# Gather in rows with transposes, input projection weights in whole-row pieces, down weights with two neighbouring rows per partition

## The diff under test

The gather makes rows (slots on partitions, 512 features per matmul), which ScalarE copies to SBUF (`copy_rows`), TensorE transposes (`x_transposes`) and ScalarE copies again (`copy_x`). The input projection's weights land in 8 pieces of 128 whole rows, and the first four column blocks are summed in four banks piece by piece as they land; the small vectors are issued by ScalarE at its start, not by SyncE, and the loads of the caches, the router and the rest on GpSimd's queue wait for the last piece. A piece of the down weights puts two neighbouring rows on a partition, and the activations are transposed with a stride of two to match.

```diff
@@ -137,6 +137,7 @@
 
         y_sb = [regA[:, 2048:2560], regA[:, 5120:5632]]
 
+        xg = x_row[:, 2, :]
         xn_row = regA[:, 10416:10416 + NT * D].rearrange("p (i n) -> p i n", i=NT)
 
         def chosen(n0, n):
@@ -188,7 +189,7 @@
             sem, ("const_landed", "vrows_landed", "gmix_landed", "kcache_landed", "vcache_landed",
                   "gatew_landed", "misc_landed", "wout_landed", "gffn_landed"))
         s_x = [sem(f"x_landed{i}") for i in range(NT)]
-        s_win = [sem(f"win_landed{j}") for j in range(7)]
+        s_win = [sem(f"win_landed{k}") for k in range(KT)]
         s_slot = [sem(f"slot_landed{j}") for j in range(SLOTS)]
         s_bgu = [sem(f"gu_bias_landed{j}") for j in range(2)]
         s_extra = [sem(f"extra_landed{j}") for j in range(EXTRA)]
@@ -205,7 +206,8 @@
         s_kout, s_tok, s_stout = map(sem, ("kv_stored", "tokens_and_bias_landed", "states_stored"))
         m_used, m_gu, m_g, m_sig, m_act, m_atr, m_aT, m_ysb, m_xg, m_xT = map(
             sem, ("slot_used", "gateup_done", "g_done", "sigmoid_done", "act_done", "act_transposed", "actT_copied",
-                  "y_copied", "x_gathered", "xT_copied"))
+                  "y_copied", "rows_gathered", "xT_copied"))
+        m_xr, m_xtr = map(sem, ("rows_copied", "rows_transposed"))
         m_ix, m_idx, m_gated, m_oh, m_pl, m_add, m_up, s_out = map(
             sem, ("slots_summed", "slots_known", "gates_placed", "pair_chosen",
                   "results_placed", "results_added", "up_done", "outputs_stored"))
@@ -217,7 +219,7 @@
         bgu_v = a["b_gate_up"].rearrange("l e (h n c) -> n (l e h) c", h=2, n=2)
 
 
-        PBANK = [n % 2 for n in range(11)] + [0, 6, 7]
+        PBANK = [4, 5, 6, 7] + [n % 2 for n in range(4, 11)] + [0, 6, 7]
 
         block = ctx.enter_context(nc.Block())
 
@@ -240,30 +242,15 @@
             sp.dma_start(con[:, :], a["const"][:, :]).then_inc(s_con, 16)
 
 
-            for j, c0 in enumerate((0, 256, 512, 768, 1024, 1280, 1536)):
-                if j == 2:
-                    r = v1
-                    for r0, n, src in ((R_CONV, 24, a["state_conv"][0].rearrange("b j c -> (b j) c")),
-                                       (R_H0, NS, a["state_h"][0]), (R_CW, 4, a["conv_w"][0]), (R_CB, 1, a["conv_b"]),
-                                       (R_BA, 1, a["b_lru_a"].rearrange("l n c -> l (n c)")),
-                                       (R_BX, 1, a["b_lru_x"].rearrange("l n c -> l (n c)")),
-                                       (R_LAM, 1, a["lru_lambda"]), (R_GR, 1, a["g_rnn_out"])):
-                        sp.dma_start(r[r0:r0 + n, :], src).then_inc(s_vrow, 16)
-                    for g in range(2):
-                        sp.dma_start(r[R_GA:R_GA + 1, :].rearrange("p (c g d) -> p g c d", g=2, d=HD)[:, g],
-                                     a["g_attn_out"].rearrange("l (g c d) -> l g c d", g=2, d=HD)[:, g]
-                                     ).then_inc(s_vrow, 16)
-                        for n, w in enumerate((a["g_q_norm"], a["g_k_norm"])):
-                            sp.dma_start(v2[n:n + 1, 64 * g:64 * g + 64], w).then_inc(s_vrow, 16)
-                sp.dma_start(w_in[:, :, c0:c0 + 256],
-                             a["w_in"][0, :, c0:c0 + 256].rearrange("(k p) n -> p k n", p=P)).then_inc(s_win[j], 16)
+            for k in range(KT):
+                sp.dma_start(w_in[:, k, :], a["w_in"][0, P * k:P * k + P, :]).then_inc(s_win[k], 16)
 
             def load_slot(s, e, odd=False):
                 if s < KT:
                     sp.dma_start(ring[:, s, :], w_gu[bass.ds(e * D + s * P, P), :]).then_inc(s_slot[s], 16)
                 else:
                     dst, landed = (extra[s - KT], s_extra[s - KT]) if odd else (ring[:, s, :], s_slot[s])
-                    src = w_dn[bass.ds(e * FF + (s - KT) * 2 * P, 2 * P), :].rearrange("(t p) n -> p t n", p=P)
+                    src = w_dn[bass.ds(e * FF + (s - KT) * 2 * P, 2 * P), :].rearrange("(p t) n -> p t n", p=P)
                     sp.dma_start(dst.rearrange("p (t n) -> p t n", t=2), src).then_inc(landed, 16)
 
             for s in range(KT):
@@ -353,6 +340,7 @@
                 for j in range(2):
                     pool.dma_start(bd[64 * j:64 * j + 64, n, :, 64 * j:64 * j + 64],
                                    w[0].rearrange("(c j) i o -> j i c o", j=2)[j]).then_inc(s_bd, 16)
+            pool.wait_ge(s_win[KT - 1], 16)
             pool.dma_start(kc[:, :, :], a["cache_k"][0].rearrange("b w k d -> w b (k d)")).then_inc(s_kc, 16)
             pool.dma_start(vc[:, :, :], a["cache_v"][0].rearrange("b w k d -> w b (k d)")).then_inc(s_vc, 16)
             pool.dma_start(wr[:, :, :], a["w_router"][0].rearrange("(k p) n -> p k n", p=P)).then_inc(s_misc, 16)
@@ -401,6 +389,17 @@
                 act.wait_ge(s, n)
 
             act.dma_start(g_bc, a["g_mix_norm"].to_broadcast([P, D])).then_inc(s_gm, 16)
+            for r0, n, src in ((R_CONV, 24, a["state_conv"][0].rearrange("b j c -> (b j) c")),
+                               (R_H0, NS, a["state_h"][0]), (R_CW, 4, a["conv_w"][0]), (R_CB, 1, a["conv_b"]),
+                               (R_BA, 1, a["b_lru_a"].rearrange("l n c -> l (n c)")),
+                               (R_BX, 1, a["b_lru_x"].rearrange("l n c -> l (n c)")),
+                               (R_LAM, 1, a["lru_lambda"]), (R_GR, 1, a["g_rnn_out"])):
+                act.dma_start(v1[r0:r0 + n, :], src).then_inc(s_vrow, 16)
+            for g in range(2):
+                act.dma_start(v1[R_GA:R_GA + 1, :].rearrange("p (c g d) -> p g c d", g=2, d=HD)[:, g],
+                              a["g_attn_out"].rearrange("l (g c d) -> l g c d", g=2, d=HD)[:, g]).then_inc(s_vrow, 16)
+                for n, w in enumerate((a["g_q_norm"], a["g_k_norm"])):
+                    act.dma_start(v2[n:n + 1, 64 * g:64 * g + 64], w).then_inc(s_vrow, 16)
 
             def square_x(i):
                 act.wait_ge(s_x[i], 16)
@@ -445,8 +444,8 @@
             evacuate(1)
 
             act.wait_ge(S["vec_tr"], 1)
-            then(act.activation(vec[:, :, :], ps[:, 6, 0:NC * N_VROWS].rearrange("p (c r) -> p c r", c=NC), ACT.Copy))
-            then(act.activation(vgq[:, :], ps[:, 6, 200:202], ACT.Copy), "vec_cp")
+            then(act.activation(vec[:, :, :], ps[:, 2, 0:NC * N_VROWS].rearrange("p (c r) -> p c r", c=NC), ACT.Copy))
+            then(act.activation(vgq[:, :], ps[:, 2, 200:202], ACT.Copy), "vec_cp")
             evacuate(2)
             act.wait_ge(S["lamabs"], 1)
             then(act.activation(small[:, 20:24], small[:, 16:20], ACT.Exp, scale=-1.0), "lamexp")
@@ -587,10 +586,14 @@
             exp_top(2)
 
 
+            def copy_rows(g, half):
+                act.wait_ge(m_xg, 2 * g + (half + 1))
+                act.activation(xg[:, 512 * half:512 * half + 512], ps[:, 5 * half, :], ACT.Copy).then_inc(m_xr, 1)
+
             def copy_x(g, half):
-                act.wait_ge(m_xg, 2 * g + (half + 1))
+                act.wait_ge(m_xtr, 2 * g + (half + 1))
                 act.activation(xT[:, 4 * half:4 * half + 4, :],
-                               ps[:, 5 * half, :].rearrange("p (k t) -> p k t", k=4), ACT.Copy).then_inc(m_xT, 1)
+                               ps[:, 7 - half, :].rearrange("p (k t) -> p k t", k=4), ACT.Copy).then_inc(m_xT, 1)
 
             def sigmoid(q):
                 act.wait_ge(m_g, q + 1)
@@ -614,18 +617,22 @@
                 if biases:
                     bias_gu(1, p * 2 + 3)
                 if ahead:
-                    copy_x(p + 1, 0)
+                    copy_rows(p + 1, 0)
+                    copy_rows(p + 1, 1)
                 copy_act(p * 2 + 1)
                 if ahead:
+                    copy_x(p + 1, 0)
                     copy_x(p + 1, 1)
 
             act.wait_ge(S["outp"], 4)
             bias_gu(0, 0)
             bias_gu(1, 1)
+            copy_rows(0, 0)
+            copy_rows(0, 1)
             copy_x(0, 0)
             copy_x(0, 1)
             act.wait_ge(S["gt_tr"], 1)
-            act.activation(gateT, ps[0:E, 7, 0:T], ACT.Copy).then_inc(S["gt_cp"], 1)
+            act.activation(gateT, ps[0:E, 3, 0:T], ACT.Copy).then_inc(S["gt_cp"], 1)
             with act.Fori(0, PAIRS - 1) as p:
                 pair(p, True, True)
             act.wait_ge(S["ovd"], 1)
@@ -636,6 +643,8 @@
                     for odd in range(2):
                         e = act.value_load(ovi[0:1, bass.ds(m * 2 + 1 + odd, 1)], min_val=0, max_val=E - 1)
                         bias_gu(odd, e)
+                    copy_rows(m + PAIRS, 0)
+                    copy_rows(m + PAIRS, 1)
                     copy_x(m + PAIRS, 0)
                     copy_x(m + PAIRS, 1)
                     pair(m + PAIRS, False, False)
@@ -1106,9 +1115,7 @@
 
 
             def project(n):
-                if n % 2 == 0:
-                    pe.wait_ge(s_win[n // 2], 16)
-                if 2 <= n <= 10:
+                if 6 <= n <= 10:
                     pe.wait_ge(S["proj_cp"], n - 1)
```

(54 more changed lines are left out.)

## The computation

```python
h = rmsnorm(x, g_mix_norm)
proj = h @ w_in                        # 1024 -> 1792: q | k | v | rnn x | rnn gate
attn = window_attention(...)           # window 128, sinks, rotary, qk-norm
rnn = gelu(yr) * rglru(causal_conv(xr))
x = x + concat(rmsnorm(attn), rmsnorm(rnn)) @ w_out
xn = rmsnorm(x, g_ffn_norm)
gates, experts = top4_softmax(xn @ w_router + b_router)      # 32 experts
for e in experts:                                             # per block of tokens
    hh = xb @ w_gate_up[e] + b_gate_up[e]                     # 1024 -> 2048
    g, up = min(hh[:, 0::2], 7), clip(hh[:, 1::2], -7, 7)
    y = ((up + 1) * (g * sigmoid(1.702 * g))) @ w_down[e] + b_down[e]   # 1024 -> 1024
x = x + sum(gate * y)
```

## The kernel as it stood

| | before |
|---|---|
| time, median of 3 | 1170.35 us (1166.92 to 1174.64) |
| time of the profiled execution | 1175.08 us |
| its span in the profile | 1173.2 us |
| TensorE matmul busy (PE) | 1113.7 us, 95% |
| VectorE busy (DVE) | 338.4 us, 29% |
| ScalarE busy (ACT) | 139.0 us, 12% |
| bytes moved, mean rate | 422.02 MB, 360 GB/s |
| mean granted TensorE clock | 0.951 |

### Profiler output for the unedited kernel

The page is one execution under the profiler, slowest core; times in us unless marked ns, Lnnn a source line. Parts: engine busy times, 40 slices in busy tenths (PEclk is TensorE's granted clock), DMA queues, the critical chain, the costliest instruction groups (busy, mean ns, idle before and its releaser), DMA issues.

```text
span 1173.2 us, 14003 instructions
## 1 busy us (share of the span) xinstructions
PE 1113.7 (95%) x5258; PEld 499.6 (43%) x5258; DVE 338.4 (29%) x666; ACT 139.0 (12%) x246; POOL 17.9 (2%) x37
## 2 busy tenths in 40 slices
PE   3979889999999999999999999999999999999996
PEld 2866447343434343434343434343343434353432
DVE  2385458212121212131312121312203131313132
ACT  2317321010101010101010100001000101010000
POOL 5000000000000000000000000000000000000000
PEclk9998895799999999999999999999979999979998
DMA  8923134799999999999999999999999999999990
GB/s 250 384 83 86 78 117 182 290 409 399 417 422 418 423 417 423 418 422 418 422 418 422 419 422 418 421 419 421 419 421 419 421 420 421 420 393 421 369 390 38
DMA packets 82860, 422.02 MB, mean 360 GB/s; under 512 B 7353, under 2 KB 14745, under 8 KB 50054
## 3 DMA queue, kind: packets, MB, share of 16 engines
q1 hardware_dynamic: 81262, 418.19, 88.0%
q0 software_dynamic: 1136, 2.71, 0.7%
q10 hardware_dynamic: 440, 0.83, 0.2%
HBM read 420.43 MB, written 2.33 MB: 360 GB/s over the span
## 4 chain that ended last, share of the span: by engine, by line
PE 74%; DMA 15%; SPq 4%; DVE 4%; ACT 2%; issue 1%; DVEq 0%; ACTq 0%
PE ps L1377 28%; PE ps L1405 16%; DMA ring<-in_w_gate_up_dram 13%; PE ps L1357 13%; PE ps L1419 4%; SPq L263 3%; PE ps L1118 3%; PE ps L1251 3%; PE ps L1385 2%; DMA regA<-in_w_in_dram 2%; PE ps L1093 2%; PE ps L1366 1%; ACT ring L491 1%; DVE regC L715 1%; PE ps L1413 1%
## 5 line engine op out<-in xcount | busy, mean ns | idle before, releaser
L1377 PE MATMUL ps<-ring,regA 128*64 128x512 f32 x2048 | 451.4, 596 | 7.2 <-DMA ring<-in_w_gate_up_dram 7.1
L1377 PEld LDWEIGHTS ps<-ring,regA 128*64 128x64 f32 x2048 | 147.2, 138 | 305.2 <-issue 279.9
L1357 PE MATMUL ps<-regA 128*128 128x128 f32 (+1 forms) x768 | 151.5, 330 | 0.0
L1043 DVE TENSOR_SCALAR regA<-ps 128x512 f32<-128x512 f32 x32 | 22.1, 692 | 416.8 <-PE ps L1385 416.8
L1357 PEld LDWEIGHTS ps<-regA 128*128 128x128 f32 (+1 forms) x768 | 116.1, 207 | 43.0 <-issue 20.0
L1405 PE MATMUL ps<-ring,regA 128*64 128x512 f32 x512 | 115.1, 603 | 0.2
L597 ACT ACTIVATE regA<-regA 128x512 f32<-128x512 f32 x32 | 20.1, 630 | 726.6 <-DVE regA L1043 726.6
L1057 DVE COPY regA<-ps 64x512 f32<-64x512 f32 x64 | 44.1, 688 | 199.3 <-PE ps L1405 198.3
L1405 PEld LDWEIGHTS ps<-ring,regA 128*64 128x64 f32 x512 | 36.7, 138 | 78.5 <-issue 77.7
L1419 PE MATMUL ps<-regA 128*128 128x512 f32 (+1 forms) x136 | 68.4, 628 | 0.0
L1118 PE MATMUL ps<-hT_t,regA 128*128 128x264 f32 x224 | 53.7, 400 | 3.5 <-DMA regA<-in_w_in_dram 3.5
(11 more groups left out here) (263 smaller groups left out, 606.9 us busy)
## 6 DMA issues: line engine op xcount, KB each, us to landing
ring<-in_w_gate_up_dram SPq DMA_DIRECT2D x256, 1024.0 KB, 19.8
ring<-in_w_down_dram SPq DMA_DIRECT2D x64, 1024.0 KB, 18.1
regA<-in_w_down_dram SPq DMA_DIRECT2D x16, 1024.0 KB, 13.7
regC<-in_w_down_dram SPq DMA_DIRECT2D x16, 1024.0 KB, 15.1
regD<-in_w_down_dram SPq DMA_DIRECT2D x16, 1024.0 KB, 15.9
hT_t<-in_w_down_dram SPq DMA_DIRECT2D x16, 1024.0 KB, 16.6
regA<-in_w_in_dram SPq DMA_DIRECT2D x7, 1024.0 KB, 12.0
regA<-in_w_out_dram SPq DMA_DIRECT2D x2, 1024.0 KB, 9.8
```

The lines of the kernel that those rows point to most:

```text
L1043: dve.tensor_scalar(g_sb, gu[:, 0::2], LIMIT, None, ALU.min).then_inc(m_g, 1)
L1357: mm = pe.matmul(ps[:, 5 * half, P * (kt % 4):P * (kt % 4) + P], xn_row[r, i, P * kt:P * kt + P], oneh[r, i, :], start=(i == 0), stop=(i = ...
L1377: mm = pe.matmul(ps[64 * h:64 * h + 64, 1 + n, :], xT[:, kt, 64 * odd:64 * odd + 64], ring[:, kt, 1024 * h + 512 * n:1024 * h + 512 * n + ...
```

## Measured

The edit hardly moved the run time (-0.37%).

| | before | after |
|---|---|---|
| time, median | 1167.73 us (1164.84 to 1175.04, 16 runs) | 1165.32 us (1162.98 to 1167.81, 16 runs) |
| ratio after to before | | 0.9963, 95% interval 0.9945 to 0.9981 |
| time of the profiled execution, its span | 1175.08, 1173.2 us | 1164.59, 1162.8 us |
| TensorE matmul busy | 1113.7 us | 1082.5 us |
| ScalarE busy | 139.0 us | 158.0 us |

The change makes the kernel faster by 0.4%: 2.4 us between the medians, 4.3 us by the ratio, where 11 were forecast. The two profiled spans differ by 10.4 us, much more than the medians: the kernel before spreads over 10 us from run to run, and its profiled run lies at the slow end. A difference of these two traces is therefore read stretch by stretch and not as a whole.

A forecast was written before the change was run, and what follows sets the result against it. Bound by a dependent chain, mostly TensorE, up to about 200 us, then from about 260 us by streaming expert weights. Projection 5, down weights 1, early pairs 2, last pair 2, first gather 1: 11 us, so 1159 us, range 1145 to 1171.

The forecast's parts named there:

- The first gather: The gather ahead of the first expert, made in rows: claimed to save 1 us.
- ScalarE's copies: Risk, outside the sum: row copies ahead of the activation copy delay the chain; with two other delays some 15 us, giving 1185 us.
- The input projection: Start of the kernel, weights landing as whole rows: claimed to save 5 us and shift the whole stream.
- the 3.55 us of waiting for the first strip: TensorE's wait between the end of the first transposes and the projection, about 22.5 to 26.0 us: claimed to go.
- the transposes ahead of it: Transposes before the projection: a start with fewer small packets may bring them 1 or 2 us forward.
- the issues ahead of the squares: Risk, outside the sum: fourteen small loads on ScalarE delay the chain; with two other delays some 15 us, giving 1185 us.
- The down weights: Expert weight stream, packets of 8 KB instead of 4 KB for a third of the bytes: 1 us, wide margin.
- "no sign": Expert weight stream: no sign seen that it runs slower while down weights are in flight, hence only 1 us.
- The gather of each pair: Each expert pair on TensorE: 6.7 us with rows and transposes in place of 8.3, so 1.6 us less.
- the 2 us put on the last pair: Last pair with a gather, which is in the chain: the lighter gather claimed to save 2 us.
- it only lengthens waits in the pairs which the stream paces: In the fourteen or so pairs paced by the stream, the lighter gather only lengthens TensorE's waits; no gain counted.
- the 2 us forecast: Early pairs, where TensorE paces (200 to 260 us): the lighter gather claimed to save 2 us.

## Looking back

### Why the prediction was wrong in size

The forecast was 1159 us, 11 us less than before; the time measured was 1165.32 us, 2.4 us less than the 1167.73 us of the kernel before beside it (ratio 0.9963, 0.9945 to 0.9981). The direction and the range held. The size did not. The main cause is one term, a new wait ahead of the first expert, which the forecast had as a gain; without it the kernel is 11.8 to 13.0 us faster than before. That this comes near the forecast of 11 is partly luck, since the other terms were wrong in both directions.

**The first gather, forecast as a gain of 1 us: this step failed.** The change puts the transposes of the second half of the gathered rows into the bank that holds the slot sums, and so makes TensorE wait, ahead of the first expert, for a copy that VectorE makes only after the whole count of overflowing experts. TensorE stood idle for 8.26 us there, and the first gate and up matmul came at 207.39 us in place of 203.33. With VectorE's copy moved into the middle of that count and nothing else, the idle time was gone and the changed kernel took 1156.93 us (ratio to before 0.9899, 0.9860 to 0.9937), 8.4 us less than without between the medians and 7.5 us between the ratios. This is the main cause of the measured outcome: the change without its new wait is worth about 1%, and the wait takes back more than half. The prediction costed the matmuls, the transposes and, as a risk, ScalarE's copies; it did not go through the new `wait_ge` lines one by one and ask when each semaphore rises in the first pair, which, unlike all later ones, has no expert work of the pair before to wait behind. The VectorE code for it, the copy behind the count, was there to be read in the kernel before. The loss went through whole, since the slots of the weight stream come free only as TensorE uses them: in the stretch 200 to 230 us the stream moved 231 GB/s, in place of 281 in the kernel before and 285 with the early copy. The gather itself was undervalued: from its start to the first gate and up matmul the kernel before took 17.0 us and the changed kernel with the early copy 13.3, so 3.7 us less and not 1. The matmuls were priced at the full clock, but this stretch begins at 0.50; and where the kernel before stayed there until 208.56 us, the clock of the changed kernel returned within the gather, at 194.33 us.

**The input projection, forecast at 5 us: gave about 1.** The first gather began at 185.14 us in place of 186.36. That the 3.55 us of waiting for the first strip would go was right (0.54 us were left). That the transposes ahead of it would come 1 to 2 us sooner was wrong: they came 2.0 us later. ScalarE now issues 14 small loads before it squares the rows, the last of them ends at 8.13 us, and the load of ScalarE's function table follows it at 8.16 us; the first square began at 9.45 us in place of 6.10. With these loads issued behind the squares, the transposes began at 15.85 us again and the experts 1.9 us sooner; the time, 1164.39 us, was too near to the changed kernel's to show it. The prediction named the issues ahead of the squares as a risk and left them out of its sum. The matmuls of the projection took about the same time in both orders, as forecast (24.6 us for the first 96, 24.4 before). The part alone, on the kernel before, had a ratio of 0.9996 (0.9971 to 1.0021).

**The down weights, forecast at 1 us: the stream gained more; how much of it reaches the time depends on the rest.** The layout alone brought the steady stream from 420 to 423 GB/s. An estimate from the two rates: the experts' 403 MB take 959 us at the one and 952 at the other, so up to 7 us. The Trainium skill, page DMA: Bandwidth & Descriptors, section Specifications, gives 435 GB/s as the ceiling of the fabric; both rates lie below it, as that says, the second at 97%. The layout alone took 1166.04 us, ratio 0.9980 (0.9953 to 1.0006), not clear of zero. In its profiled execution TensorE, with the old gather, stood 6.3 us ahead of the kernel before at 1025 us and then lost 7.7 us in a stretch of half clock near the end. With the gather in rows and the early copy already there, the down weights and the projection together brought the ratio from 0.9944 to 0.9899, 5.3 us, with overlapping intervals; by the traces about 1 us of that is the projection's, which leaves an estimate of 4 us for the down weights. That "no sign" of a slower stream could be seen while down weights are in flight was a reading of stretches of 3 us, too coarse for 0.7%.

**The gather of each pair, forecast at 1.6 us of TensorE's time: 1.1 measured,** since a matmul of 512 columns took 5.93/12 = 0.49 us in it and not 0.46. Of the 2 us put on the last pair 1.1 were there. That it only lengthens waits in the pairs which the stream paces was right, but those were not fourteen: in the first six pairs of the kernel before, up to 541 us, the trace shows no wait of TensorE for a weight slot. The kernel with the gather in rows and the early copy, without the other two parts, took 1163.23 us against 1170.14 (ratio 0.9944, 0.9924 to 0.9964). Its lead over the kernel before was 2.9 us where the experts begin, 4.3 us at 541 us and 4.7 at 1025, so 1.4 to 1.8 us for the pairs behind the first gather, near the 2 us forecast. With the last gather that makes 5.8 of the 6.9 us.

The prediction did not see that the kernel before lost TensorE's clock within gathers: two stretches of 17.1 us at 0.50 of the granted clock, the five steps around one of them taking 24.4 us in place of 16.7. No kernel profiled with the gather in rows had one. Where the stream paces, such a stretch is absorbed: the first, at 847 us, put the kernel before 5.3 us further back by 909 us, and by 1025 us 5.0 of them were made up. The second, at 1028 us, cost 5.3 us that stayed (the stream fell to 407 GB/s in 1040 to 1100 us). That is the most likely reason why the kernel before ranged over 10 to 15 us from run to run and the changed one over 5: within the kernel before, the slower runs are mostly those with the lower mean clock. That the one makes the other in all runs is inferred, and so is any share of it in the difference of the medians, where about 1 us is left for it.

The ratios of the three parts alone multiply to 0.9980 x 0.9996 x 0.9996 = 0.9972, within the interval of the whole. With the wait gone they would be 0.9920, and the kernel with all three and the early copy measured 0.9899 (0.9860 to 0.9937): additive within the measurement. That a faster stream needs a lighter TensorE beside it is not shown.

### What to carry to other kernels

Go through every new semaphore wait of a change for the first turn of a loop as well as for a later one: a wait that is hidden by the work of the turn before is bare in the first. When a bank or buffer is reused, the copy that frees it belongs as early in its engine's order as its input allows; here one moved line was worth 8 us. Where transfers and TensorE are nearly balanced, ask of every saving whether it falls in turns that the engine or the transfers pace, and how long each phase lasts; and look at the spread of the runs beside the median, since a lost stretch early was made up here and one near the end was not.

### What the runs showed of the hardware

- Rows of 8 KB on each partition, in place of two of 4 KB for a third of the bytes, carried a saturated stream at 423 GB/s in place of 420, with 66,476 packets in place of 82,860 in the whole kernel (60,348 in the changed one, which has the projection's larger pieces too).
- The granted clock fell to 0.50, the 1.2 GHz level, for 17.1 us in the midst of work without a gap: TensorE was busy 17.10 of 17.10 us, and 6.34 of the 6.90 us before in one case, 6.80 of 6.80 in the other of the kernel before. Where it fell, the engine was in the gather of 128 columns per matmul, each with a weight load of its own; five such stretches in three kernels all began there, and none in the kernels that gather with 512 columns. The Trainium skill, page TensorE: Matmul & The Clock Gate, section What's actually happening, has it that "the default state is throttled, and activity releases the throttle". The trace does not agree for these stretches: the clock fell and stayed down while the records have the engine busy. What starts them is open.
- The first matmuls of the projection took 9.86 us for 32 in the kernel before and 17.21 us for 64 in the changed one, where 32 took 7.32 us later: about 2.6 us extra in both, at a granted clock that the profile gives as 1.00. That figure has no record behind it: in the kernel before the trace's first clock record, at 1.00, begins at 31.07 us, and up to there the matmuls started every 0.44 us, from there on every 0.22 us (30.49 us, with the same two spacings, in the changed kernel). Most likely they ran at the lower level until then.
- The first gather began at half clock in every kernel. In columns the clock came back 5 us into the first expert (208.56 us in the kernel before), in rows within the gather (194.33 us in the changed kernel), and there it fell again at 197.74 us; it did so too, at 197.42 us, in the kernel with the early copy, whose TensorE did not stop.
